# Attention on one core: TensorE's order of values, reciprocals' transpose and the second head's probability transposes

## The diff under test

In the loop over pairs, `values(u - 1)` and `recip_transpose(u - 1)` are issued before `prob_transposes(u, 1)` instead of after it. The queues of VectorE and ScalarE are unchanged.

```diff
                 prob_transposes(u, 0)
                 if u + 1 < PAIRS:
                     scores(u + 1)
-                prob_transposes(u, 1)
                 if u:
                     values(u - 1)
                     recip_transpose(u - 1)
+                prob_transposes(u, 1)
             values(PAIRS - 1)
             recip_transpose(PAIRS - 1)
             pe.wait_ge(mixed, PAIRS)
```

## The computation

```python
def attend(q, k, v):
    s = jnp.einsum('bqhgd,bkhd->bhgqk', q, k, preferred_element_type=jnp.float32) * (HEAD_DIM ** -0.5)
    p = jax.nn.softmax(s, axis=-1).astype(v.dtype)
    return jnp.einsum('bhgqk,bkhd->bqhgd', p, v)

def attend_latent_blocks(q, k_all, v_all):
    B_, L = q.shape[:2]
    nb = L // Q_BLOCK
    qb = jnp.moveaxis(q.reshape((B_, nb, Q_BLOCK) + q.shape[2:]), 1, 0)
    o = lax.map(lambda qblk: attend(qblk, k_all, v_all), qb)
    return jnp.moveaxis(o, 0, 1).reshape(B_, L, ATTN_WIDTH)
```

## Where the time went without the edit

| | |
|---|---|
| time, median of 3 runs | 1298.59 us (1296.34 to 1301.31) |
| profiled execution: time, span | 1297.98 us, 1296.1 us |
| TensorE busy over the span | 1194.7 us (92%) |
| probability transposes (L892), first and last start | 183.2 and 307.2 us |
| from 190 to 308 us: busy TensorE / VectorE / ScalarE | 112.05 / 91.00 / 63.52 us of 118 |
| granted TensorE clock in that stretch | 0.99 |

### Its profile

How to read it: one execution, slowest core, us unless ns; L and a number is a source line. 1 busy time by engine, 2 the same in 40 slices (tenths; PEclk the granted TensorE clock), 3 DMA queues, 4 the chain that set the end, 5 groups by cost and what they waited for, 6 DMA issues and landing times.

```text
span 1296.1 us, 14328 instructions
## 1 busy us (share of the span) xinstructions
PE 1194.7 (92%) x4482; PEld 608.5 (47%) x4483; DVE 538.6 (42%) x1287; ACT 245.6 (19%) x456; POOL 280.3 (22%) x167
## 2 busy tenths in 40 slices
PE   7997969998999899999999999999999999998680
PEld 2244537665455444544444444444444444443330
DVE  0247847774557533332333323333233332322225
ACT  2024345554001111111111111111111111110001
POOL 1026754000000112222222222222222222221112
PEclk9899989999999999999999999999999999998795
DMA  9904319102003499999999999999999999977634
GB/s 357 366 1 173 151 65 364 68 1 98 17 33 146 148 323 351 356 338 333 343 344 343 331 333 335 346 342 333 337 344 344 333 314 332 340 227 232 212 84 146
DMA packets 60969, 323.55 MB, mean 250 GB/s; under 512 B 12162, under 2 KB 12162, under 8 KB 32386
## 3 DMA queue, kind: packets, MB, share of 16 engines
q1 hardware_dynamic: 41348, 270.62, 53.4%
q0 software_dynamic: 19584, 52.46, 19.9%
HBM read 299.44 MB, written 42.47 MB: 264 GB/s over the span
## 4 chain that ended last, share of the span: by engine, by line
PE 78%; DVE 10%; issue 5%; DMA 5%; ACT 2%; SPq 0%; DVEq 0%; POOLq 0%; ACTq 0%; POOL 0%
PE psum L975 36%; PE psum L981 19%; PE psum L1064 4%; PE psum L951 4%; PE psum L841 3%; DMA acc_rows<-xm,sidx 3%; DVE stat L1203 3%; PE psum L773 3%; PE psum L892 2%; DVE negmax L1273 1%; DMA xm<-h_rows,gidx 1%; PE psum L1076 1%; DVE recips L1280 1%; ACT xres L666 1%; PE psum L854 1%
## 5 line engine op out<-in xcount | busy, mean ns | idle before, releaser
L975 PE MATMUL psum<-ring,lnr 128*128 128x512 f32 x1088 | 481.3, 595 | 0.0
L975 PEld LDWEIGHTS psum<-ring,lnr 128*128 128x128 f32 x1088 | 202.6, 191 | 230.0 <-issue 229.9
L981 PE MATMUL psum<-ring,vr 128*128 128x512 f32 x544 | 254.0, 610 | 4.3 <-DVE vr L1574 2.8
L1472 DVE SCALAR_TENSOR_TENSOR pmix<-psum,iw,pmix 128x256 f32<-128x256 f32 x64 | 30.9, 483 | 371.8 <-ACT pmix L730 371.8
L981 PEld LDWEIGHTS psum<-ring,vr 128*128 128x128 f32 x544 | 99.5, 192 | 106.5 <-issue 104.9
L518 POOL DMA_INDIRECT acc_rows<-xm,sidx x64 | 102.5, 1602 | 150.6 <-DVE xm L1495 123.6
L1495 DVE TENSOR_TENSOR xm<-psum,bc 128x1024 f32<-128x1024 f32 x64 | 78.4, 1225 | 113.6 <-PE psum L981 113.6
L721 ACT ACTIVATE lnr<-psum 128x512 f32<-128x512 f32 x128 | 69.5, 594 | 269.2 <-PE psum L1064 269.2
L473 POOL TENSOR_TENSOR bc<-ring,bc 128x4096 f32<-128x4096 f32 x8 | 72.9, 9112 | 119.0 <-ACT ring L619 119.0
L730 ACT ACTIVATE pmix<-psum 128x256 f32<-128x256 f32 x64 | 24.6, 384 | 388.8 <-PE psum L975 388.8
L509 POOL DMA_INDIRECT xm<-h_rows,gidx x32 | 33.5, 1048 | 218.7 <-DVE gidx L1467 218.7
(11 more groups left out here) (226 smaller groups left out, 1145.7 us busy)
## 6 DMA issues: line engine op xcount, KB each, us to landing
ring<-in_w_gate_dram SPq DMA_DIRECT2D x68, 1024.0 KB, 6.2
ring<-in_w_up_dram SPq DMA_DIRECT2D x68, 1024.0 KB, 9.0
ring<-in_w_down_dram SPq DMA_DIRECT2D x68, 1024.0 KB, 10.0
ring<-in_w_mod_dram SPq DMA_DIRECT2D x8, 2048.0 KB, 7.2
ring<-in_w_mod_dram SPq DMA_DIRECT2D x8, 1024.0 KB, 11.5
xres<-in_x_dram SPq DMA_DIRECT2D x2, 2048.0 KB, 9.4
ring<-in_w_in_dram SPq DMA_DIRECT2D x1, 4096.0 KB, 25.2
ring<-in_w_out_dram SPq DMA_DIRECT2D x1, 4096.0 KB, 13.9
```

The lines of the kernel that those rows point to most:

```text
L975: last = mm(PS[bank].rearrange("p (u f) -> p u f", u=2), lhs(c), w[:, :, c, :], start=(c == 0), stop=(c == DC - 1))
L981: last = mm(PS[bank + q], lhs[:, P * c:P * c + P], w[:, c, 512 * q:512 * q + 512], start=(c == 0), stop=(c == 1))
```

## On the chip

The kernel now needs 2.0% more time.

The changed kernel takes 1325.35 us (median of 4 runs, 1323.91 to 1326.75) against 1299.95 us (1296.34 to 1301.5) for the kernel before on the same chip: ratio 1.0199, 95% interval 1.0171 to 1.0228. It is slower by about 25 us.

What follows compares the result with a forecast made beforehand. The prediction took a ring through three engines, not TensorE alone, to bound the attention stage; 1.2 us more in each of 22 periods (26 us) plus some 0.7 us in the last pair gave 1325.5 us, range 1318 to 1334.

Steps and rivals of the forecast that it cites:

- 22 periods: Attention stage: each period from pair to pair grows by 1.2 us over 5.2 us, 26 us in all.
- the last pair: End of attention stage: some 0.7 us more, its values waiting for the second copy and the preceding mix on VectorE.
- ring of seven terms: Attention stage: new loop from copy through maximum, exponential, scores, values, reciprocals and transposes, 6.30 us against 5.2 us.
- hand-offs: Passing between steps of the new attention ring: estimated 0.1 us, taking 6.30 to about 6.4 us.
- exponential to the held scores: Attention ring: ScalarE's exponential for the second head, before the next pair's scores of that head, 0.90 us.
- held scores to values: Attention ring: three quarters of the scores (1.63 us) stand before the values, 1.22 us.
- values to reciprocals' transpose: Attention ring: the values on TensorE, ahead of the reciprocals' transpose, 1.53 us.
- reciprocals' transpose to second transposes: Attention ring: the reciprocals' transpose on TensorE, ahead of the second head's transposes, 0.33 us.
- second transposes to their copy: Attention ring: the second head's transposes, before VectorE's copy can start, 0.87 us.
- VectorE's in-order queue: Attention stage: holds the second head's row maximum behind a copy that cannot start until the second transposes end.
- the clock to hold: Attention stage: granted clock of 0.99 expected to stay, with TensorE still busy over three quarters of the time.
- counter-case: Attention stage: early maximum keeps the old 5.2 us ring, early values fill TensorE's 0.26 us wait; time 1293 us.

## Afterwards

### Why the prediction was right, and where its terms were off

The main cause of the measured outcome: with the values ahead of the second head's transposes, those transposes end so late that VectorE's queue, which holds the next row maximum of that head behind their copy, delays the exponential, and so the scores, and so the values again. This ring through three engines takes 6.47 us a pair. The kernel before takes 5.19 us, set by another ring: first transposes, VectorE's copy, mix, reciprocals and first row maximum, ScalarE's exponential and copy, next first transposes. Proof by one edit: with that maximum taken ahead of the copy, and TensorE's changed order kept, the period was 5.39 us and the time 1304.92 us, against 1325.35 us with the change alone and 1297.69 us for the kernel before beside that run. The same move under TensorE's order of before left the period at 5.19 us (1294.93 us against 1297.3), so it is no gain of its own.

- The prediction said that no work is removed, that 22 periods grow by 1.2 us each and the last pair by 0.7 us, 27 us in all, and that the time is 1325.5 us. Measured: 1325.35 us. Between the two profiled executions the attention stage grew by 29.4 us. Counted from one set of first transposes to the next, 21 periods took 108.9 us before (196.25 to 305.14) and 135.8 after (197.16 to 332.96), 5.19 and 6.47 us each and 26.9 us more in all: 1.28 us a period where 1.2 was forecast. The period ahead of them took 1.0 us more, and the stretch ahead of that one 0.7 us more, where nothing was forecast.
- That the time was met to 0.15 us is luck. The executions of one kernel lie 3 to 5 us apart here, and the difference of the medians, 25.4 us, is 3.4 us less than that of the two profiled executions (spans of 1296.1 and 1324.9 us).
- Its ring of seven terms came to 6.30 us, 6.4 with hand-offs. The same steps, from start to start in the changed kernel, add up to 6.47 us, with four terms off:

| step | predicted | measured |
|---|---|---|
| copy to row maximum | 0.46 | 0.47 |
| maximum to exponential | 0.99 | 0.99 |
| exponential to the held scores | 0.90 | 1.04 |
| held scores to values | 1.22 | 1.49 |
| values to reciprocals' transpose | 1.53 | 1.46 |
| reciprocals' transpose to second transposes | 0.33 | 0.16 |
| second transposes to their copy | 0.87 | 0.86 |

  The scores wait until the row sum has been read out behind the exponential, and three quarters of the scores took 1.49 us rather than 0.75 x 1.63, because the split leaves some of them without a partner (first point of the last section). In the other direction, a set of matmuls starts before the one ahead of it has run out in the records, so busy times are too long for the step from one start to the next. The errors of +0.41 and -0.24 us leave 0.17, for which the prediction had put 0.1 as hand-offs.
- It expected the last pair to cost 0.7 us. From the last pair's first transposes to the pool mixer's matmuls it took 7.52 us before and 8.38 after, 0.86 us more. Both last sets of values waited 1.26 us for the mix of the pair ahead of them, where only the last had waited, 0.87 us, before: 1.65 us more. Against that, the last second transposes no longer wait the 0.67 us that they had waited for ScalarE's copy.
- It put the loss on VectorE's in-order queue. The trace bears it out: the maximum starts at 242.26, the moment the copy lets it, though its scores ended at 239.37 (237.82 + 1.55), 2.89 us earlier. The Trainium skill states the same in "PSUM — Partial Sum Buffer", Engine vs sequencer instructions: the queues of ScalarE and VectorE are strictly first in, first out. By that rule, the trace agrees.
- It named the values as part of the ring. With the values alone moved the kernel took 1323.26 us (6.36 us a pair); with the reciprocals' transpose alone moved it took 1296.56 us (5.18 us a pair), ratio 1.0000 to the kernel before.
- It did not mention the second effect of the order, the wait of 0.67 us before the first transposes. Given a PSUM tile of its own for each head in ScalarE's half, the kernel took 1324.33 us at 6.47 us a pair: the wait moved from the transposes to the scores. So it costs nothing while the main ring holds. With that ring shortened, the period stopped at 5.39 us, 0.20 above the kernel before, with this wait in full. The chain of waits there runs through TensorE and that one copy alone: second transposes 0.67 us, ScalarE's copy 0.50, first transposes 0.85, scores 1.50, values 1.46, reciprocals' transpose 0.26, hand-offs 0.16, together 5.40. That the wait sets those 0.20 us is argued from this trace, and no run took away both.
- It expected the clock to hold. In the steady pairs it did: the granted clock was 1.00 from 200 to 330 us after and from 200 to 302 us before. Around the start of the stage it was lower, as the last section tells.
- Its counter-case, that the maximum comes early and the early values fill a 0.26 us wait, did not occur: VectorE waited 2.04 us in each pair for the second transposes.

### What to carry to other kernels

When engines are pipelined over iterations, write down each ring that returns to its own start one iteration later, and add it up from start to start. In these runs the longest ring was the period, though TensorE was busy for 113 of 130 us in the changed kernel. Work moved ahead on one engine is not free if another engine's queue has something urgent behind the result that is now late; look at what stands next in that queue. A chain of waits that shows one of two events ending within 0.1 us of each other needs a run that takes one of them away.

### What the runs showed of the hardware that was not expected

- A wait between the two heads' scores costs more than the wait. Each head's matmuls take 64 rows, and before, the eight of a pair came in twos, one of each head, 0.07 us apart (243.68 and 243.76), and took 1.63 us together. In the changed kernel the first head's first two run alone in 0.91 us, and the six others take 1.55 us, of which the last two (245.04 and 245.36) run alone again. The single records are as long as before (nanoseconds, shortest, median and longest, in the steady pairs of the kernel before and the one after):

```profile
L880 PE MATMUL psum<-kq x160: 482/482/587, 202.2 to 301.9; 64*128 64x384 f32 x160
L880 PE MATMUL psum<-kq x162: 482/483/587, 199.8 to 329.4; 64*128 64x384 f32 x162
```

  So no record took in a wait. TensorE's busy time over the attention stage rose from 118.7 to 135.0 us for the same 1072 instructions, and that of the scores from 180 us on from 40.4 to 58.5 us: matmuls of the two heads that ran side by side now run partly one after the other. The Trainium skill, "Perfetto Trace Analysis", Tensor Engine Instruction, calls the end that the profiler gives for this engine an estimate, worked out from the instruction's size. By that rule, the trace agrees: equal matmuls have equal records, whatever wait follows them.
- The granted clock was at its lower level for some microseconds around the start of this stage, at another moment in each profiled execution: 0.50, the lower level of 1.2 GHz, from 184 to 192 us in the changed kernel, against 1.00 from 184 to 188 and 0.72 from 188 to 192 before. With the order of before and only VectorE's row maximum moved ahead of the copy it was 0.64 and 0.50 in the same two stretches, and with that move and the changed order on TensorE it was 0.63 from 180 to 184 and back to 0.94 from 184. In the changed kernel the scores at 183.26 already ran slow (1.47 us for three rows, 0.91 before), ahead of the first instruction that the change moves. Six transposes took 1.51 us there (187.40) and 0.84 before (188.15). So the clock can account for part of the 1.6 us that the stage lost ahead of the steady pairs, and not for the loss in them.
